# Retention, heads one to three: gated outputs turned by transposing DMAs instead of TensorE

### What is the reference?

```python
def head_norm(o, g):
    of = o.astype(jnp.float32)
    mu = jnp.mean(of, axis=-1, keepdims=True)
    var = jnp.mean(jnp.square(of - mu), axis=-1, keepdims=True)
    y = (of - mu) * lax.rsqrt(var + EPS) * g.astype(jnp.float32).reshape(RET_HEADS, RET_DV)
    return y.astype(o.dtype)

def retention_mixer(h, w_in, log_decay, gn_g, w_out, s_init, rope):
    ...
    q, k, v, g = jnp.split(h @ w_in, [D_MODEL, 2 * D_MODEL, 2 * D_MODEL + D_INNER], axis=-1)
    ...
    o_f, s_f = retention_scan(q, k, v, log_gamma[0], s_init[:, 0])
    o_b, s_b = retention_scan(q[:, ::-1], k[:, ::-1], v[:, ::-1], log_gamma[1], s_init[:, 1])
    o = head_norm(o_f + o_b[:, ::-1], gn_g).reshape(B, L, D_INNER)
    return (o * jax.nn.silu(g)) @ w_out, jnp.stack([s_f, s_b], axis=1)
```

### What does the change do?

For heads 0, 1 and 2 of both retention layers, the transposes on TensorE are dropped. SyncE issues one transposing DMA for each pair, 128x1024 bf16 (256 KB) from SG straight to V, as soon as ScalarE has written both tiles of the pair. ScalarE then multiplies V in place with the norm weight. The gates of the next head wait for the DMA that has read their part of SG. The in-place step of the last pair stands behind the first state copies of the next head. Head 3 stays as it was.

```diff
--- before.py
+++ after.py
@@ -103,7 +103,7 @@
         return self
 
     transpose = activation = tensor_tensor = tensor_scalar = scalar_tensor_tensor = matmul
-    tensor_copy = reciprocal = memset = bn_stats = bn_aggr = dma_start = matmul
+    tensor_copy = reciprocal = memset = bn_stats = bn_aggr = dma_start = dma_start_transpose = matmul
 
 
 def _param_layout():
@@ -359,8 +359,9 @@
         st_out = [[Count(nc, f"st_out{d}{k}", 16) for k in range(2)] for d in range(2)]
         y_out = [Count(nc, f"y_out{k}", 16) for k in range(4)]
         y2_out = [Count(nc, f"y2_out{k}", 16) for k in range(4)]
+        zt_in = [Count(nc, f"zt_in{k}", 16) for k in range(5)]
         counts = [pe_done, act_done, dve_done, pool_done, prm_in, cond_in, *wo_in, wo3_in, *wx_in, *wg_in, *cwo_in, rope_in, taps_in, *u8_in, *c_in,
-                  *x_in, *ada0_in, *wa_in, *wb_in, *ada_in, *ext_in, *st_out[0], *st_out[1], *y_out, *y2_out]
+                  *x_in, *ada0_in, *wa_in, *wb_in, *ada_in, *ext_in, *st_out[0], *st_out[1], *y_out, *y2_out, *zt_in]
         banks = Banks()
 
         def ada_slot(l, ot):
@@ -684,8 +685,6 @@
                     for s in range(NSEG):
                         ret_vg(l, h, 1, 2 * s)
                         ret_vg(l, h, 1, 2 * s + 1)
-                        if s == 0 and h > 0:
-                            ret_zt(l, h - 1, 4)
                         if s > 0 and h in (1, 2):
                             for ft in (2 * s - 2, 2 * s - 1):
                                 for bi in BI:
@@ -711,7 +710,7 @@
                                     ret_out(l, h - 1, ft, bi)
                             for i in BLOCK0[r][0:2]:
                                 out_step(l, i)
-                        if r >= 1:
+                        if r >= 1 and h == H - 1:
                             ret_zt(l, h, r - 1)
                         if h == H - 1:
                             for i in BLOCK0[r][2:4]:
@@ -955,7 +954,7 @@
             def ret_gate(l, h, t):
                 q.wait_ge(pe_done, ("vg", l, h, 1, t))
                 if h > 0:
-                    q.wait_ge(pe_done, ("zt", l, h - 1, t // 2))
+                    q.wait_ge(zt_in[t // 2], (l, h - 1))
                 e.activation(out=SG[:, t, :], in_=ps[banks.where[("vg", l, h, 1, t)]][:], func=AF.Silu).then_inc(*act_done.mark(("free", ("vg", l, h, 1, t))))
 
             def ret_ks(l, h, r):
@@ -1009,6 +1008,13 @@
                     q.wait_ge(act_done, ("rsd", l, h, r))
                     q.wait_ge(dve_done, ("free", ("ro", l, h, 2 * r + c)))
                     e.activation(out=SG[:, 2 * r + c, :], in_=TF[2 + c][:], func=AF.Identity, scale=SMALL[:, b0 + 16 + c:b0 + 17 + c]).then_inc(*act_done.mark(("sgo", l, h, 2 * r + c)))
+
+            def ret_z_in_place(l, h, r, j):
+                q.wait_ge(zt_in[r], (l, h))
+                for c in range(4):
+                    zv = V[h % 2][:, 2 * r:2 * r + 2, c * 128:(c + 1) * 128]
+                    last = e.activation(out=zv, in_=zv, func=AF.Identity, scale=prm("gng", j * 16 + h * 4 + c, 1))
+                last.then_inc(*act_done.mark(("z", l, h, r)))
 
             def ret_z(l, h, r, j):
                 q.wait_ge(pe_done, ("zt", l, h, r))
@@ -1035,8 +1041,6 @@
                     for s in range(NSEG):
                         ret_gate(l, h, 2 * s)
                         ret_gate(l, h, 2 * s + 1)
-                        if s == 0 and h > 0:
-                            ret_z(l, h - 1, 4, j)
                         for r in SEGK[s]:
                             if h == 0 or r == 4:
                                 ret_ks(l, h, r)
@@ -1046,6 +1050,8 @@
                         if s < 3:
                             ret_state(l, h, 0, s + 1)
                             ret_state(l, h, 1, 2 - s)
+                            if s == 0 and h > 0:
+                                ret_z_in_place(l, h - 1, 4, j)
                         elif s == 4:
                             ret_last_state(l, h)
                     if h + 1 < H:
@@ -1060,7 +1066,7 @@
                             for which in (1, 0):
                                 ret_r1(l, h + 1, which)
                         if r >= 1:
-                            ret_z(l, h, r - 1, j)
+                            (ret_z_in_place if h + 1 < H else ret_z)(l, h, r - 1, j)
                         if h == H - 1:
                             for i in BLOCK0[r]:
                                 rms_square(l + 1, *STEPS[i])
@@ -1614,6 +1620,12 @@
                             q.wait_ge(act_done, ("free", ("y", l, c0 + 1, g // 2)))
                             e.dma_start(out=C[CG * g:CG * (g + 1), pr - 1].rearrange("p f c t -> p f (c t)"), in_=YF[s0][:, g, :]).then_inc(*c_in[s0].mark(("c", l, pr - 1)))
 
+            def turned_out(l, h, r):
+
+                q.wait_ge(act_done, ("sgo", l, h, 2 * r + 1))
+                e.dma_start_transpose(out=V[h % 2][:, 2 * r:2 * r + 2, :].rearrange("p t (c m) -> p (t c) m", m=128),
+                                      in_=SG[:, 2 * r:2 * r + 2, :].rearrange("p t v -> p (t v)")).then_inc(*zt_in[r].mark((l, h)))
+
             def ret_layer(l, j):
                 q.wait_ge(dve_done, ("t1", l - 1, 15, 2))
                 q.wait_ge(pe_done, ("g", l - 1, 0, 0))
@@ -1628,6 +1640,9 @@
                         else:
                             q.wait_ge(pe_done, ("sqmm", l, 2, 7))
                         e.dma_start(out=FST[d][:], in_=ext_d[j, d, h].rearrange("(t p) v -> p t v", p=128)).then_inc(*ext_in[d].mark((l, h)))
+                    if h > 0:
+                        for r in range(NSEG):
+                            turned_out(l, h - 1, r)
                     for s in range(NSEG):
                         state(l, j, h, 0, s)
                         state(l, j, h, 1, SEGB[s])
```

### What did one profiled run look like?

How to read it: one execution, slowest core, us unless ns; L and a number is a source line. 1 busy time by engine, 2 the same in 40 slices (tenths; PEclk the granted TensorE clock), 3 DMA queues, 4 the chain that set the end, 5 groups by cost and what they waited for, 6 DMA issues and landing times.

```text
span 1591.0 us, 29433 instructions; the slowest of 8 cores (1584.4 to 1591.0 us)
## 1 busy us (share of the span) xinstructions
PE 1488.0 (94%) x9624; PEld 823.4 (52%) x9624; DVE 955.5 (60%) x1848; ACT 853.1 (54%) x1773; POOL 171.3 (11%) x287
## 2 busy tenths in 40 slices
PE   1699999999999999998989999999999999999995
PEld 0266666455554545544446666644554454554542
DVE  1354445974746675765775434488564656666677
ACT  2723336765665637356383333576575574545735
POOL 4012212100000000001111212030000000000000
PEclk9799999999999999999999999999999999999998
DMA  9768895915055562636945798593414646175243
GB/s 212 129 126 146 151 175 92 167 24 107 14 133 120 114 153 30 158 79 136 159 71 107 126 175 150 113 155 58 73 47 80 172 80 157 31 158 107 80 93 133
DMA packets 131523, 182.68 MB, mean 115 GB/s; under 512 B 11952, under 2 KB 59056, under 8 KB 131120
## 3 DMA queue, kind: packets, MB, share of 16 engines
q0 software_dynamic: 59968, 94.91, 39.6%
q1 hardware_dynamic: 70832, 85.36, 18.3%
q10 hardware_dynamic: 576, 0.52, 0.1%
HBM read 206.18 MB, written 47.19 MB: 159 GB/s over the span
## 4 chain that ended last, share of the span: by engine, by line
PE 80%; DVE 7%; DMA 4%; ACT 4%; issue 4%; DVEq 0%; SPq 0%; ACTq 0%; POOLq 0%
PE ps L478 15%; PE ps L595 13%; PE ps L574 8%; PE ps L586 7%; PE ps L671 6%; PE ps L494 5%; PE ps L563 4%; PE ps L646 3%; DMA XT<-xT 3%; PE ps L479 2%; PE ps L632 2%; PE ps L596 2%; PE ps L631 2%; PE ps L672 2%; DMA st<-FST 1%
## 5 line engine op out<-in xcount | busy, mean ns | idle before, releaser
L595 PE MATMUL ps<-WB,HT 128*128 128x512 bf16 x1120 | 267.8, 379 | 12.2 <-DVE AR L1323 7.1
L478 PE MATMUL ps<-HT,WA 128*128 128x512 bf16 (+1 forms) x1176 | 239.6, 345 | 10.7 <-ACT HT L784 8.9
L1201 DVE SCALAR_TENSOR_TENSOR XT<-ps,MOD,XT 128x512 f32<-128x512 f32 (+1 forms) x240 | 150.4, 657 | 82.7 <-PE ps L576 43.8
L595 PEld LDWEIGHTS ps<-WB,HT 128*128 128x128 bf16 x1120 | 108.2, 98 | 143.9 <-issue 17.3
L1153 DVE TENSOR_TENSOR WB<-ps,FST 128x512 bf16<-128x512 f32 (+1 forms) x96 | 57.6, 602 | 190.4 <-ACT FST L800 188.2
L478 PEld LDWEIGHTS ps<-HT,WA 128*128 128x128 bf16 x1176 | 113.1, 98 | 108.6 <-issue 14.7
L800 ACT ACTIVATE FST<-ps 128x512 f32<-128x512 f32 (+1 forms) x96 | 50.4, 526 | 212.1 <-PE ps L479 202.2
L574 PE MATMUL ps<-AR 128*128 128x512 bf16 (+1 forms) x720 | 137.7, 343 | 2.6 <-ACT TB L901 2.6
L586 PE MATMUL ps<-HT,WA 128*128 128x512 bf16 (+1 forms) x672 | 135.5, 343 | 1.7 <-DVE AR L1323 1.7
L574 PEld LDWEIGHTS ps<-AR 128*128 128x128 bf16 x720 | 69.9, 98 | 62.6 <-issue 4.9
L671 PE MATMUL ps<-AR,ADA 128*128 128x512 bf16 (+1 forms) x432 | 100.1, 343 | 1.7 <-DMA ADA<-rwout 1.7
(11 more groups left out here) (239 smaller groups left out, 2766.9 us busy)
## 6 DMA issues: line engine op xcount, KB each, us to landing
st<-FST SPq DMA_DIRECT2D x160, 256.0 KB, 3.1
WA<-cwin POOLq DMA_DIRECT2D x68, 256.0 KB, 7.0
WB<-rwvg POOLq DMA_DIRECT2D x16, 1024.0 KB, 13.2
AR<-WB SPq DMA_DIRECT2D x128, 90.0 KB, 9.0
ADA<-adaw POOLq DMA_DIRECT2D x32, 256.0 KB, 7.6
FST<-adaw POOLq DMA_DIRECT2D x32, 256.0 KB, 7.7
AR<-cwout POOLq DMA_DIRECT2D x16, 512.0 KB, 30.9
WA<-rwqk POOLq DMA_DIRECT2D x32, 256.0 KB, 5.7
```

The source lines that it names most:

```text
L478: e.matmul(pa[:, :n], lhsT=w[:, kt, :], rhs=HT[:, kt, t0:t0 + n], start=(kt == 0), stop=False)
L595: e.matmul(pv[:], lhsT=HT[:, kt, t * 128:(t + 1) * 128], rhs=wv[:, kt, :], start=(kt == 0), stop=False)
L1201: e.scalar_tensor_tensor(out=XT[:, ft, t0:t0 + n], in0=pbank(key)[:, :n], scalar=MODS[l][:, 16 + ft, cond_of(bi):cond_of(bi) + 1], in1=XT[ ...
```

### What were the times without the change?

| what | value |
|---|---|
| time, median of 3 runs | 1598.19 us (1597.47 to 1684.83) |
| profiled execution, its own time | 1592.55 us |
| its span on the slowest core | 1591.0 us (1584.4 to 1591.0 over the cores) |
| TensorE matmul busy | 1488.0 us, 94% |
| VectorE busy | 955.5 us, 60% |
| ScalarE busy | 853.1 us, 54% |
| GpSimd busy | 171.3 us, 11% |
| chain that ended last | TensorE 80%, VectorE 7%, DMA 4%, ScalarE 4%, issue 4% |
| window 500 to 580 us: TensorE, VectorE, ScalarE busy | 78.95, 53.52, 44.16 of 80 us |
| the same window: granted clock, DMA share | 1.00, 0.47 |
| transposing matmuls of `ret_zt` (L654, L656, L657) | 15.5 + 13.2 + 8.8 us busy, 40 pairs |

### What was predicted before the run?

The prediction took TensorE to bound the kernel where the change acts: 1598.2 us less 13.5 us of transposes gives 1584.7 us, plus about 1 us of new small waits. It predicted 1586 us, with a range from 1577 to 1630 us.

### What happened to the run time?

Change in run time: +1.4%.

The changed kernel takes 1618.28 us (median of 4 runs, 1617.51 to 1625.08) beside 1597.83 us for the kernel before (median of 4, 1595.23 to 1684.83). The ratio is 1.0143, with a 95% interval of 1.0107 to 1.0179: the change costs about 23 us, where a gain of about 12 us was forecast. In some executions of any kernel the cores of one die run at a lower granted clock and take longer; every ratio here leaves such executions out, so it can differ from the quotient of two medians.

The account below looks back on a forecast made before the run.

Parts of the forecast that it names:

- TensorE bounds this part, so its work is what counts.: Window 500 to 580 us: TensorE is busy 78.95 of 80 us, so removed matmul work is gained unless something new makes it wait.
- The transposes cost 0.45 us a pair, 30 pairs are 13.5 us.: Eight transposes of a pair on TensorE take 0.45 us, not 0.94; 3 heads x 5 pairs x 2 layers save 13.5 us.
- A turning DMA lands in 4 to 9 us, so that ScalarE hardly waits.: Transfer before ScalarE's scaling: estimated from a 3.1 us store and 9.0 us copies, within 9.9 us before ScalarE stalls.
- About 1 us of new small waits.: Whole kernel: an estimated 1 us of new small waits, added to 1584.7 us.
- The strongest way to the slower side: Five transfers per head in one queue: at 12 us each, lag adds 10.5 us per head, 63 us, giving 1648 us; chance one in five.
- The sum.: Whole kernel: 1598.2 - 13.5 = 1584.7 us, plus an estimated 1 us of new small waits; predicted 1586 us.

### Why was the prediction wrong?

The main cause of the 23 us lost: at the start of heads 1 and 2 of both layers, the transposing DMA of the last pair runs beside 2 MB of weight loads, and takes 15.1 to 17.1 us where it usually takes 3.1 us. ScalarE waits for it, TensorE waits 7 to 9 us for ScalarE and then works at the lower clock. With the weight loads of heads 2 and 3, which are the ones that it meets, cut to a sixteenth and nothing else changed, the kernel took 0.9976 of the kernel before, where with them it takes 1.0143, a difference of about 27 us.

The measured 1618.28 us lies inside the stated range of 1577 to 1630 us, but that is luck: the upper part of the range stood for a lag adding up in the queue, which did not happen.

Step by step:

- *TensorE bounds this part, so its work is what counts.* Right, in both directions: it is why the four waits of TensorE cost more than the saved transposes gave.
- *The transposes cost 0.45 us a pair, 30 pairs are 13.5 us.* Right for a pair: from head 0's first score matmul to head 1's the changed kernel takes 76.43 us, and 76.85 us with the last pair left on TensorE. But it was not all that the transposes cost. With them went six waits of 1.05 us for PSUM banks, a gain that the forecast did not have. That the whole kernel gained 14.8 us with the last pair left on TensorE, and 13.2 us (0.83%) with those loads cut and the last pair scaled early, is near 10.8 and 13.5 us only since losses elsewhere cancel the bank waits (see the sum below).
- *A turning DMA lands in 4 to 9 us, so that ScalarE hardly waits.* This is the step that failed. The usual one lands sooner, in 3.1 us, but one range was put on all five pairs of a head, and the last pair took 15.1 to 17.1 us at the four places where the projection needs it next. The last is issued within 3 us of the next weights' loads, and it is also the one that TensorE needs soonest. The 9.0 us of the 90 KB copies inside the chip, taken as the upper bound, are the median of one core; in the same execution it was 5.7 us on two others. The trace of the kernel before had what was needed: GpSimd issues the four 256 KB loads from 530.78 us on and the 1 MB load at 533.89 us, ScalarE finishes the last pair at 531.94 us, and the DMA share from 535 to 545 us is above 1:

```profile
530.61 1.33 ACT L1011 ACTIVATE AR<-TFS,SMALL 128x512 bf16<-128x512 f32 x2
...
530.78 0.54 POOL L1530 DMA_DIRECT2D WA<-rwqk  x1 [45.62 <-PE ps L587]
...
533.89 0.76 POOL L1538 DMA_DIRECT2D WB<-rwvg  x1
...
535.00:540.00 5.00, 5.00 (x33) 2.70 (x31) 1.36 (x3) 4.99 (x10) 0.00 (x0) 1.00 1.06 141
540.00:545.00 5.00, 5.00 (x26) 2.45 (x25) 3.84 (x6) 4.20 (x5) 0.00 (x0) 1.00 1.04 143
```

- *About 1 us of new small waits.* The change also moved the scaling of the last pair behind four state copies on ScalarE. The prediction gave that move no price. It costs four waits of 2 us, and about 9 us in time: with those loads cut the kernel took 0.9976 of the kernel before with the scaling late, and 0.9917 with it early.
- *The strongest way to the slower side: all five transfers over 9.9 us each, the lag adding up in the queue.* Slower it was, but not so. No queue builds up, since the usual transfer lands in 3.1 us and the pairs come some 10 us apart. With the last pair left on TensorE, ScalarE waited 11.2 us in all for turned pairs, and TensorE waited for none of it. One transfer of five does the damage. The 12 us assumed for each transfer came from no row; the transfers that met the loads took 15.1 to 17.1 us, all others at most 7.9 us. The Trainium skill, "VectorE: DVE Perf Modes", section "The three transpose paths", gives 1309 ns for a block turned by DMA. Eight blocks of one transfer landed in 3.1 us here, so blocks of one DMA do not add up in that way, and the measurement decides.
- *The sum.* It had the gain of 13 us and neither loss. By the ratios it is -13 us with both losses taken away (0.9917), +9 us for the place of the scaling (to 0.9976) and +27 us for the collision with the loads (to 1.0143). The collision's 27 us agree with the traces: the six stretches from one head's first score matmul to the next head's took 559.4 us with the full loads and 533.3 us with those loads cut, 26.1 us (means of the eight cores). But the 13 us are a balance. With both losses taken away these stretches took 523.3 us, 19.1 us less than the 542.4 us before, which fits 13.5 us of transposes and 6.3 us of bank waits; and the rest of the span took 1052.9 us, 6.8 us more than before. In the changed kernel the rest took 8.3 us more. Most of it is lost in the first 20 us of head 3 of the two layers, where TensorE waits for ScalarE; why ScalarE is late there stays open.

The Trainium skill says in "Advanced Engine Details and Errata", section "X-Bar Transpose (TRN2)", that on this chip "transpose DMAs are as fast as regular DMAs". In the median over a run the traces come near to that: 3.1 us for the transposing DMA, 2.4 us for a plain copy of the same bytes between the same tiles. Beside the weight loads they do not: 17.1 and 8.3 us at the same boundary.

The Trainium skill says in "DMA: Bandwidth & Descriptors", section "Queues, rings and completion order", that a DMA engine takes turns between queues packet by packet. If the packets that the profile counts are those of the rule, a transfer cut into more of them loses more to a neighbour. The 30 transposing DMAs added 31,679 packets for 7.84 MB, some 248 bytes each; 30 plain copies in their place added 4,319. No run here varied the packets alone, so that is an explanation that fits and is not shown.

### What carries over to other kernels?

A DMA's landing time depends on the moment and not on its size alone; the same 256 KB took 3.1 us and up to 17.1 us: before moving work to a DMA, look at what else is issued within the same few microseconds, above all where both are set off by the end of the same phase. Judge each instance of a repeated step by its own slack; here, with the last of five pairs left on TensorE, the kernel took 0.9907 of the time before. Add up the stretch that changed and the rest of the span apart: a total near the forecast can be a larger gain and a loss elsewhere. A transfer that is moved out of the way goes beside another one: when the loads were held back and the last pair was scaled early, VectorE waited 25.1 us for state stores in place of 10.5 us, and the kernel took 1.0039 of the time before.

### What did the runs show of the hardware?

- A transposing DMA of 256 KB inside the chip landed in 3.1 us in the median, and in 15.1 to 17.1 us beside 2 MB of loads; a plain copy of the same bytes in 2.4 us, and in 8.3 us beside the same loads.
- An idle stretch of 9 us on TensorE lost 2.5 us more behind it: the granted clock was 0.50 from 545 to 553 us, though TensorE worked again from 549.45 us.
- Taking the transposes out of TensorE's order took away more than their 0.45 us a pair: waits of 7.1 us in all for PSUM banks fell to 0.8 us.
- Eight 128x128 bf16 transposes in a row cost TensorE 0.45 us, 56 ns each.
